# Regrouping the stages of a software-pipelined retention loop

**Profiler page.** One profiled execution on the slowest core, in us unless ns is written; L12 is line 12 of the kernel. 1 busy time (PEld: TensorE's weight loads), 2 busy tenths in 40 slices (PEclk: granted clock), 3 DMA queues, 4 the chain that ended last, 5 costly groups with the idle time before them and its releaser, 6 DMA issues.

```text
span 1223.1 us, 15771 instructions; the slowest of 8 cores (1209.6 to 1223.1 us)
## 1 busy us (share of the span) xinstructions
PE 929.9 (76%) x4938; PEld 445.1 (36%) x4938; DVE 479.3 (39%) x972; ACT 384.0 (31%) x748; POOL 100.0 (8%) x126
## 2 busy tenths in 40 slices
PE   0034997872298229979799858939999999999997
PEld 0032443432243214434344323414444444444443
DVE  0056231745474643343344453303442443234311
ACT  3543231224422442322223732302333233233300
POOL 2310001510052101000000001100000000000000
PEclk9998888885598559989899988969999999999999
DMA  9990064205000908552715228962200220120012
GB/s 219 241 132 13 6 98 66 39 1 91 13 1 1 138 1 143 111 144 36 172 46 150 79 104 148 141 124 98 92 1 18 104 87 1 57 100 35 1 35 86
DMA packets 52608, 97.03 MB, mean 79 GB/s; under 512 B 2592, under 2 KB 34608, under 8 KB 52528
## 3 DMA queue, kind: packets, MB, share of 16 engines
q0 software_dynamic: 37664, 43.13, 23.9%
q1 hardware_dynamic: 14864, 52.90, 12.6%
HBM read 122.36 MB, written 16.79 MB: 114 GB/s over the span
## 4 chain that ended last, share of the span: by engine, by line
PE 59%; DMA 14%; DVE 11%; ACT 6%; issue 6%; another core or an unknown queue 2%; POOL 1%; DVEq 1%; ACTq 0%; SPq 0%; POOLq 0%
PE ps L380 58%; DMA w<-w_ff 6%; DMA xs<-x 4%; DMA ring<-ada_w 3%; ACT onb L359 2%; PE ps L388 2%; DVE tmp L362 2%; DVE gst L696 1%; DVE xs L362 1%; DVE hT L368 1%; DMA ring<-w_in 1%; ACT hT L359 1%; DVE gmv L699 1%; DVE tmp L371 1%
## 5 line engine op out<-in xcount | busy, mean ns | idle before, releaser
L380 PE MATMUL ps<-w,hidden 128*128 128x512 bf16 x1024 | 225.1, 381 | 26.2 <-DMA w<-w_ff 20.9
L380 PE MATMUL ps<-h2T,w 128*128 128x512 bf16 x768 | 166.2, 379 | 0.0
L380 PEld LDWEIGHTS ps<-w,hidden 128*128 128x128 bf16 x1024 | 100.0, 98 | 147.3 <-issue 30.7
L380 PE MATMUL ps<-ring,hT 128*128 128x512 bf16 x512 | 127.9, 413 | 19.6 <-ACT u_tok L359 10.9
L362 DVE TENSOR_TENSOR hidden<-relu 128x512 bf16<-128x512 f32 x128 | 88.3, 692 | 127.8 <-ACT relu L359 127.8
L359 ACT ACTIVATE relu<-ps 128x512 f32<-128x512 f32 x128 | 76.4, 597 | 149.2 <-PE ps L380 145.4
L380 PEld LDWEIGHTS ps<-h2T,w 128*128 128x128 bf16 x768 | 75.1, 98 | 90.6
L380 PE MATMUL ps<-hT,ring 128*128 128x512 bf16 x384 | 92.1, 399 | 5.7 <-DVE tmp L371 5.6
L359 ACT ACTIVATE junk<-ps 128x1024 bf16<-128x1024 f32 x32 | 32.7, 1022 | 183.4 <-PE ps L380 183.4
L380 PEld LDWEIGHTS ps<-ring,hT 128*128 128x128 bf16 x512 | 53.1, 105 | 87.9 <-issue 39.7
L359 ACT ACTIVATE esc<-ps,cc 128x512 f32<-128x512 f32 x64 | 42.8, 686 | 108.5 <-PE ps L380 85.1
(11 more groups left out here) (130 smaller groups left out, 968.9 us busy)
## 6 DMA issues: line engine op xcount, KB each, us to landing
w<-w_ff POOLq DMA_DIRECT2D x16, 1024.0 KB, 13.1
xs<-x1d SPq DMA_DIRECT2D x28, 512.0 KB, 3.9
ring<-ada_w POOLq DMA_DIRECT2D x12, 1024.0 KB, 19.8
xs<-x SPq DMA_DIRECT2D x24, 512.0 KB, 4.9
x1d<-xs SPq DMA_DIRECT2D x16, 512.0 KB, 3.2
out<-xs SPq DMA_DIRECT2D x16, 512.0 KB, 2.9
ring<-w_in POOLq DMA_DIRECT2D x7, 1024.0 KB, 17.4
xa<-x SPq DMA_DIRECT2D x8, 512.0 KB, 9.1
```

The costliest lines, as they stand in the source:

```text
L380: ins = e.matmul(o_, lhsT=l_, rhs=r_, start=st_, stop=sp_)
```

**Starting point.**

- time, median of 3 runs (lowest to highest): 1225.84 us (1222.44 to 1228.13)
- the profiled execution: its time; its span on the slowest core: 1224.63 us; 1223.1 us
- spans of the 8 cores: 1209.6 to 1223.1 us
- busy: PE, DVE, ACT, POOL: 929.9, 479.3, 384.0, 100.0 us
- stretch 265 to 345 us (first pass): PE, DVE, ACT busy; granted clock: 32.01, 39.94, 28.07 of 80 us; 0.57
- stretch 412 to 448 us (second pass): PE, DVE, ACT busy; granted clock: 10.18, 19.03, 15.92 of 36 us; 0.50

**Reference program.**

```python
scores  = jnp.einsum('bnihd,bnjhd->bnhij', qc, kc) * d_intra
o_intra = jnp.einsum('bnhij,bnjhe->bnihe', scores, vc)
kv      = jnp.einsum('bnjhd,bnjhe->nbhde', kc * k_decay[:, :, None], vc)
def step(state, kv_n):
    return state * chunk_decay[None, :, None, None] + kv_n, state
_, states = lax.scan(step, jnp.zeros_like(kv[0]), kv)
o_cross = jnp.einsum('bnihd,nbhde->bnihe', qc * q_decay[:, :, None], states)
o = (o_intra + o_cross).reshape(B, S, H, d).astype(jnp.float32)
mu  = jnp.mean(o, axis=-1, keepdims=True)
var = jnp.mean(jnp.square(o - mu), axis=-1, keepdims=True)
o_norm = ((o - mu) * lax.rsqrt(var + EPS)).reshape(B, S, RET_WIDTH).astype(g.dtype)
return jax.nn.silu(g) * o_norm
```

**Change tried.** The parts of a step are split further and recorded in another order. Each step's VectorE work was: mask (A1), decay of the state, addition to the state, statistics, aggregation, reciprocal, bias, gate product. It is now: mask, statistics, decay, reciprocal, addition, aggregation, bias, gate product. On TensorE the transposes of tile i-3 stand right behind A2's products as before, now ahead of the hook. ScalarE's order within a step is as before: four copies of the state, square root, four scalings. The one dependency buffer for the norm's small tiles becomes five. No operation is added or left out. The core of the diff:

```diff
+            ok = lambda T: T0 <= T < T0 + HT_
...
+            def st1(T):
+                if 0 < T < NT - 1:
+                    tt(Rst[:], Rst[:], cdt, ALU.mult, [BR, Bcf], [BR])
+
+            def st2(T):
+                if T >= NT - 1:
+                    return
                 p2 = T % 2
...
+                if T == 0:
+                    cp(Rst[:], ps[:, 4, :], [Bps[4]], [BR] + RG)
+                else:
+                    tt(Rst[:], Rst[:], ps[:, 4, :], ALU.add, [BR, Bps[4]], [BR])
+                for hh in range(4):
+                    act(Sbf[p2][:, hh * 128:(hh + 1) * 128], Rst[:, hh * 128:(hh + 1) * 128], AF.Copy, [BR], [BSbf[p2]],
+                        scale=float((1.0 - 2.0 ** (-5.0 - hh)) ** 128))
+
+            def b_stats(T):
+                p2 = T % 2; b_o = OB[T % 3]
                 for hh in range(4):
                     S.op("dve", (lambda e, hh=hh: e.bn_stats(out=gst[:, p2, hh, :], in_=ps[:, b_o, hh * 128:(hh + 1) * 128])),
-                         [Bps[b_o]], [Bgn[p2]])
+                         [Bps[b_o]], [Bgst[p2]])
+
+            def b_aggr(T):
+                p2 = T % 2
                 for hh in range(4):
...
-            partA1(T0)
+            a1(T0)
             for i in range(T0, T0 + HT_ + 3):
-                if i + 1 < T0 + HT_:
-                    partA1(i + 1)
-                if i < T0 + HT_:
-                    partA2(i)
+                if ok(i + 1): a1(i + 1)
+                if ok(i - 1): b_stats(i - 1)
+                if ok(i):
+                    a2_pe(i)
+                    st1(i)
+                if ok(i - 3): c_tr(i - 3)
+                if ok(i - 2): b_recip(i - 2)
+                if ok(i):
+                    st2(i)
                     if hooks and (i - T0) in hooks:
                         hooks[i - T0]()
-                if T0 <= i - 1 < T0 + HT_:
-                    partB1(i - 1)
-                if T0 <= i - 2 < T0 + HT_:
-                    partB2(i - 2)
-                if T0 <= i - 3 < T0 + HT_:
-                    partC(i - 3)
+                if ok(i - 1): b_aggr(i - 1)
+                if ok(i - 2): b_norm(i - 2)
+                if ok(i - 3): c_out(i - 3)
```

More of the change, by code:

```diff
@@ L346, in build @@
         Bgn = [Buf("gn0"), Buf("gn1")]
+        Bgst = [Buf("gst0"), Buf("gst1")]; Bgmv = [Buf("gmv0"), Buf("gmv1")]; Bgsq = [Buf("gsq0"), Buf("gsq1")]
+        Bgrs = [Buf("grs0"), Buf("grs1")]; Bgnb = [Buf("gnb0"), Buf("gnb1")]
         Besc = [Buf(f"esc{i}") for i in range(8)]
@@ L657, in retention_pass, with a1, a2_pe @@
             RG = [Bxs[0]]
-            def partA1(T):
-                tt_ = T - T0
-                p2 = T % 2
+            ok = lambda T: T0 <= T < T0 + HT_
+            def a1(T):
+                tt_ = T - T0; p2 = T % 2
                 tsl = slice(tt_ * 128, (tt_ + 1) * 128)
[L663 to L670, removed]
+                mms([(ps[:, p2, hh * 128:(hh + 1) * 128], kT[:, hh, tsl], qT[:, hh, tsl], True, True) for hh in range(4)],
+                    [BkT[tt_], BqT[tt_]], [Bps[p2]])
+                tt(sTm[p2][:], ps[:, p2, :], maskT, ALU.mult, [Bps[p2], Bcf], [BsTm[p2]])
+            def a2_pe(T):
+                tt_ = T - T0; p2 = T % 2
                 tsl = slice(tt_ * 128, (tt_ + 1) * 128)
-                b_o, b_kv = OB[T % 3], 4
+                b_o = OB[T % 3]
                 lst = []
@@ L680, in partA2 @@
                 if T < NT - 1:
[L681 to L692, removed]
-                p2 = T % 2
-                b_o = OB[T % 3]
+                    mms([(ps[:, 4, hh * 128:(hh + 1) * 128], k_tok[:, tt_, hh * 128:(hh + 1) * 128], v_tok[:, tt_, hh * 128:(hh + 1) * 128], True, True)
+                         for hh in range(4)], [Bk[tt_], Bv[tt_]], [Bps[4]])
@@ L695, in partB1 @@
+            def b_stats(T):
+                p2 = T % 2; b_o = OB[T % 3]
                 for hh in range(4):
                     S.op("dve", (lambda e, hh=hh: e.bn_stats(out=gst[:, p2, hh, :], in_=ps[:, b_o, hh * 128:(hh + 1) * 128])),
-                         [Bps[b_o]], [Bgn[p2]])
+                         [Bps[b_o]], [Bgst[p2]])
+            def b_aggr(T):
+                p2 = T % 2
                 for hh in range(4):
-                    S.op("dve", (lambda e, hh=hh: e.bn_aggr(out=gmv[:, p2, hh, :], in_=gst[:, p2, hh, :])), [Bgn[p2]], [Bgn[p2]])
@@ L700, in partB1, with b_recip @@
-                act(gsq[:, p2, :], gmv[:, p2, :, 1], AF.Sqrt, [Bgn[p2], Bc], [Bgn[p2]], bias=epsb[:])
-            def partB2(T):
+                    S.op("dve", (lambda e, hh=hh: e.bn_aggr(out=gmv[:, p2, hh, :], in_=gst[:, p2, hh, :])), [Bgst[p2]], [Bgmv[p2]])
+                act(gsq[:, p2, :], gmv[:, p2, :, 1], AF.Sqrt, [Bgmv[p2], Bc], [Bgsq[p2]], bias=epsb[:])
+            def b_recip(T):
                 p2 = T % 2
-                b_o = OB[T % 3]
-                S.op("dve", (lambda e: e.reciprocal(out=grs[:, p2, :], in_=gsq[:, p2, :])), [Bgn[p2]], [Bgn[p2]])
-                stt(gnb[:, p2, :], gmv[:, p2, :, 0], -1.0, grs[:, p2, :], ALU.mult, ALU.mult, [Bgn[p2]], [Bgn[p2]])
+                S.op("dve", (lambda e: e.reciprocal(out=grs[:, p2, :], in_=gsq[:, p2, :])), [Bgsq[p2]], [Bgrs[p2]])
@@ L707, in partB2, with b_norm @@
+            def b_norm(T):
+                p2 = T % 2; b_o = OB[T % 3]
+                stt(gnb[:, p2, :], gmv[:, p2, :, 0], -1.0, grs[:, p2, :], ALU.mult, ALU.mult, [Bgmv[p2], Bgrs[p2]], [Bgnb[p2]])
                 for hh in range(4):
                     act(onb[p2][:, hh * 128:(hh + 1) * 128], ps[:, b_o, hh * 128:(hh + 1) * 128], AF.Identity,
[L709 to L713, removed]
+                        [Bps[b_o], Bgrs[p2], Bgnb[p2]], [Bon[p2]] + (RG if T < 2 else []), scale=grs[:, p2, hh:hh + 1], bias=gnb[:, p2, hh:hh + 1])
@@ L714, in partC, with c_tr, c_out @@
+            def c_tr(T):
+                p2 = T % 2; b_t = 6 + p2
                 pv = psb(b_t)
                 trs([(pv[:, hh * 128:(hh + 1) * 128], onb[p2][:, hh * 128:(hh + 1) * 128]) for hh in range(4)], [Bon[p2], Bc], [Bps[b_t]], ident_b)
+            def c_out(T):
+                p2 = T % 2; b_t = 6 + p2
+                pv = psb(b_t)
                 tt(retoutT[:, T // 4, :, (T % 4) * 128:(T % 4 + 1) * 128], pv[:, 0:512].rearrange("p (h i) -> p h i", h=4),
```

**Forecast.** A loop through three engines bounds the retention passes; some nine steps save 9 us, two drains 8, hooks slightly more: at most 17 to 18 us, counted as 15, giving 1211 us, range 1204 to 1219.

**After the run.** The kernel now needs 1.8% less time.

The kernel after the change takes 1205.56 us in the median. Against the kernel before the ratio is 0.9821 (95% interval 0.9797 to 0.9846), about 22 us less; the profiled execution took 1202.78 us with a span of 1201.2 us. Executions in which the cores of one die ran at a lower granted clock are left out of every comparison here; the trace of the first experiment caught one, so its rows are read on core 3, and its lengths on cores 0 to 3, of the other die.

What follows compares the result with a forecast made beforehand.

Steps and rivals of the forecast that it cites:

- No engine is full; a loop through three engines sets the step.: Retention passes: a step takes 7.50 us, the output product waits 6.22 us for scalings; VectorE's own work about 5.6 us.
- run ahead of the addition, while VectorE waits for TensorE anyway: VectorE in a retention step: the statistics, 1.50 us, leave the 3.10 us stretch between the state's addition and the scalings.
- Copies and root become the limit: ScalarE behind the addition: copies 1.51 us, root 0.30; scalings begin after about 2.1 us, not 3.10; step about 6.5 us.
- Steps with a hook save about half a microsecond more: Retention steps with a hook: about half a microsecond saved beyond a plain step, as the copies hide behind the hook.
- The drain of a pass: End of each pass, 20.6 us: loses about 4 us beyond the step's gain; two passes, 8 us.
- I count 15: Whole kernel: 15 us counted of at most 17 to 18; first steps gain nothing, later weight loads may take some back.
- the discount: Cut from 17 to 18 us to 15 for the first steps of a pass and later weight loads.
- The way that could have made it slower: Statistics delay state and copies 1.5 us a step over about nine steps, less the drain's gain; near 1233 us; slower 0.02.

Runs made afterwards that it cites:

- the first experiment: Split buffers, old order: the kernel before with five dependency buffers for the norm's small tiles in place of one; ratio 0.9963, about 4.5 us less.

**Why the forecast had the direction and most of the mechanism right, and the size too small.**

The main cause: the norm's statistics, 1.50 us of VectorE work in each step, left the loop through TensorE, VectorE and ScalarE that sets the retention passes. Before, they stood between the addition to the recurrent state and the scalings of the norm, for which the output product waits. Now they run while ScalarE scales and VectorE has nothing else to do. The step fell from 7.50 to 6.24 us, and the kernel by about 22 us (ratio 0.9821, 0.9797 to 0.9846). That needed both parts of the change: split buffers in the old order gave a ratio of 0.9963, the new order with one shared buffer about 0.990 (two executions), and split buffers with the statistics alone moved 0.9829. By the lengths of the two retention passes in the traces these are 5.7, 9.3 and 19.8 us of the whole change's 21.5.

The forecast was 1211 us, 15 us less than before, with a range of 1204 to 1219. The measured 1205.56 us lies near the low end of it. That the range was met doesn't show that all of the mechanism was seen: it would also have held the new order with one shared buffer (1213.98 and 1213.44 us), which has less than half of the passes' gain.

Point by point:

- "No engine is full; a loop through three engines sets the step." Right. The wait that ends last ahead of the product is still the one for the scalings, now 3.95 us where the steady steps had 5.2 (the forecast's 6.22 us was the first such wait of the pass, the longest). VectorE, the busiest of the three there, still has idle time: without it a step held 5.1 us of VectorE's work before and 4.8 after, a little less than the forecast's 5.6.
- The statistics "run ahead of the addition, while VectorE waits for TensorE anyway". Right for the whole change: VectorE is still idle for 1.42 us ahead of the addition. The forecast passed over the condition for it, and this is the part of the mechanism that it did not have. Reading the order of the instructions, it took the new order for sufficient and said nothing of the split buffers. A buffer shared with the scalings holds the statistics back until these have ended: with the new order and one buffer VectorE waited 2.35 us for them in a step, the addition came 2.23 us behind the product's start instead of 1.54, and the steps stayed at 6.91 us or more.
- "Copies and root become the limit", and a step falls "from 7.5 to about 6.5 us". The limit was named rightly, and the term was too large. It added the copies, the root and the gaps to 2.1 us where 3.10 had been. Measured from the same point, the start of VectorE's work behind the addition (403.31), the scalings begin at 405.15, 1.84 us later. The root begins at 404.96, before the copies' group has ended at 405.06, and the scalings begin 0.09 us after that end, so the root adds almost nothing. That makes 1.26 us a step, and not 1.0.
- "Steps with a hook save about half a microsecond more". Too small. The two full hook steps on the chain of waits fell from 9.17 to 7.13 and from 9.51 to 7.13 us, 0.8 and 1.1 us more than a plain step. The reason given, that ScalarE's copies of the state hide behind the hook, holds: in the first of these two steps they end at 298.34, and the root begins at 299.12, behind VectorE's copy for the hook and the aggregation.
- The drain of a pass, from its last products to its last transposes, "loses an estimated 4 us beyond the step's gain". The size was right: from the last state copy to the end of the last scaling the passes fell by 4.2 and by 5.2 us, the second with a step's gain in it. The reason given, that the last tiles' norm no longer queues behind the last product, is only a part of it: the new order with one buffer shortens these two ends by 1.5 and 1.8 us, the second again with a step's gain in it, and the split buffers in the old order by 2.0 and 3.6. In the kernel before, the last two groups of statistics waited 1.99 and 2.27 us for scalings that shared their buffer.
- "I count 15", where the terms gave 17 to 18, "since the first steps of a pass gain nothing and later weight loads may take some back". The first steps do gain next to nothing. In the first pass the copies of tile 2 even come 1.4 us later behind those of tile 0 than before, but then TensorE waits for a weight load on every core of both traces, and the product behind it starts 10.2 to 13.2 us behind the copies of tile 0 before the change and 10.0 to 13.5 us after it. In the second pass the copies of tile 10 follow those of tile 8 by 8.50 us before and 8.31 after (medians of the eight cores). But the state's copies make seven steps in the first pass and six in the second, and nine are what is left without the first two of each: the sum had passed over them already, and the discount took them off once more. The later weight loads took nothing back. The products of the last two hooks wait 0.5 us for the state's addition and not for their weights, and behind the passes the kernel took 766.4 us before and 765.9 after. Between the passes the medians went from 62.35 to 63.25 us, no more than what the cores of one trace differ by.
- In sum, nine steps saved 13.6 us: 8.5 in the first pass, from its first product behind the weight load to the copies of tile 7, and 5.1 in the second, from the copies of tile 10 to those of tile 14. The forecast had 9 us and about half a microsecond for a hook. Of the 7 us by which it fell short this is the largest part, some 3.6 us, and the discount of 2 to 3 us the next.
- The way that could have made it slower, statistics that delay the addition on a VectorE without slack, did not come with the whole change (its own sum, 13.5 us less 8 for the two ends, gives 1231 us and not the 1233 it names). It is half seen with the new order and one buffer, where the addition is late by 0.7 us; even there the step is shorter than before.

VectorE and ScalarE run their work in the recorded order here. On ScalarE the bias that the scalings need was ready at 404.39, and they began at 405.15, behind the copies. On VectorE, in the new order with one buffer, the state's decay stood behind the statistics that waited 2.35 us and began at 404.97, though the copies that last read the state had ended at 401.25 (399.74 and 1.51). The Trainium skill, on its page "PSUM — Partial Sum Buffer", section "Engine vs sequencer instructions", says that these engines' queues are strict FIFO; the trace agrees.

What is left in the step, 6.24 us after the change, runs from the addition's start to the copies' 0.84 us (402.70 to 403.54), from there to the scalings 1.61, to the product 2.25, and to the next addition 1.54. That the copies now set the limit is read from these rows; a run that shortens them was not made.

**What to carry to other kernels.**

In a software pipeline the length of a step is the sum around the loop that carries the dependency, and an instruction of an in-order engine belongs to that loop as soon as it stands between two that do, even if nothing in the loop needs it: move it to where its engine is idle. Then look at what else it waits for, since a dependency kept for a whole group of small tiles can tie it to a late reader of another tile, and the new order is worth only part of its gain. And count each stretch once: steps that are left out of a sum because they gain nothing need no discount behind it, and time that later stages may take back wants a row that shows their limit.

**What the runs showed that was not expected.**

- Order and buffers gain more together than apart: by the passes' lengths 9.3 and 5.7 us alone, 21.5 together.
- Two groups on ScalarE that don't write the same buffer overlap in the records: the root begins 0.10 us before the copies' group ends (404.96 and 405.06), and the scalings 0.19 us after the root's start, though the root's record lasts 0.28 us. The forecast's sum of durations came out 0.26 us a step too long, most of it for that reason.
- Every core keeps the same step: four steps of the first pass take 33.66 to 33.68 us on all eight cores before the change, and 26.95 to 27.04 us after it.
